# First attention scores inside the last value tile, seven places for output weights, and some of VectorE's work in another order

## The diff under test

Four edits. (1) In the last value tile TensorE computes half 0, then the scores of attention unit 0, then half 1; ScalarE evicts that tile in two halves, and the second block of unit 1's scores waits for the second. (2) The output weights get seven places: the three of before and four over the keys' tile `kT`, loaded from the last unit's scores on. (3) VectorE does the last state update after the key weights' last low part, scales the second delta output after the first key tile's keys, and makes the value weights' low parts in key tiles 2 to 5 where it was 0 to 3; the key weights' quarter 2 is one step earlier in the order. (4) SyncE issues the store of the convolution's rows and the third latent tile ahead of its wait for the state.

```diff
 HALVED = ("kx", "vx", "ks", "yy", "st")
 N_SLOT = 3
+N_OUT = 7
 N_RAW = 3
...
             [("f3", 2), ("kx", 0), ("vx", 0)], [("f3", 3)],
             tile(0), [("qs", 0)], tile(1), [("qk", 0)], tile(2), [("qk", 1)], tile(3) + [("qe", 0)], tile(4), tile(5), tile(6)]
-    late += [[("ks", NT - 1), ("on", 0)], [("yy", NT - 1), ("uk", 0), ("ul", 0), ("oo", 1), ("uk", 1)], [("st", NT - 1)], [("uk", 2), ("uk", 3), ("on", 1)]]
+    late += [[("ks", NT - 1), ("on", 0)], [("yy", NT - 1), ("uk", 0), ("ul", 0), ("oo", 1), ("uk", 1)], [("st", NT - 1), ("uk", 2)], [("uk", 3), ("on", 1)]]
     total = NQC + NG
...
     qn, qr = (x.rearrange("p (h n) -> p h n", n=QW) for x in (qall[:, 0:H * QW], qall[:, H * QW:]))
     kT = at(A0, H, T)
+    w_late = [at(A0 + 2 * T * i, KD, 256) for i in range(N_OUT - N_SLOT)]
     krT = at(QS, T)
...
     WH, WL = ([at(W0 + 2048 + 2048 * s + 1024 * part, KD, P, dt=F32R) for s in range(2)] for part in range(2))
     wq = [at(W0 + 2048 * s, KD, 256) for s in range(N_SLOT)]
+    w_places = [wq[(i + 2) % N_SLOT] for i in range(N_SLOT)] + w_late
     gate_rows = at(W0 + 6144, 4, 256)
...
     s_xt = sem("inverse_tile_ready")
     s_q = [sem(f"query_weights_loaded_{i}") for i in range(N_SLOT)]
+    s_vh = sem("last_value_half_ready")
     s_qf = sem("first_query_weights_loaded")
...
         return 6 if t == 2 else 2 * (t % 2)
 
+    NX = 2 + H
+
     out_banks = PS[:, 6:8].rearrange("p b (h n) -> p (b h) n", h=H // 2)
...
             for to, lo in parts:
                 sp.dma_start(wq[(i - 1) % N_SLOT][:, :, to:to + width], source[:, :, lo:lo + width]).then_inc(s_q[i % N_SLOT], 16)
+        sp.dma_start(o["conv"], edge[:, :, :]).then_inc(s_so, 16)
+        sp_latent(sp, 2)
         sp.wait_ge(s_S, 2 * NT)
         sp.dma_start(o["delta"], S).then_inc(s_so, 16)
-        sp.dma_start(o["conv"], edge[:, :, :]).then_inc(s_so, 16)
-        sp_latent(sp, 2)
         sp_latent(sp, 3)
...
         sp.dma_start(xq, a["x"].rearrange("(k p) n -> p k n", p=P)[:, :, T - TQ:T]).then_inc(s_xq, 16)
         for i in range(1, 12):
-            if i >= N_SLOT:
-                sp.wait_ge(s_oc, 2 * (i - N_SLOT + 1))
+            if i == N_SLOT:
+                sp.wait_ge(s_sc, NX)
+            if i >= N_OUT:
+                sp.wait_ge(s_oc, 2 * (i - N_OUT + 1))
             sp_out_weights(sp, i)
...
     def sp_out_weights(sp, i):
         name = ("w_o_dn", "w_o_mla", "w_out")[i // 4]
-        sp.dma_start(wq[(i + 2) % N_SLOT], a[name][0].rearrange("(k p) n -> p k n", p=P)[:, :, 256 * (i % 4):256 * (i % 4) + 256]).then_inc(s_w[i % N_SLOT], 16)
+        sp.dma_start(w_places[i % N_OUT], a[name][0].rearrange("(k p) n -> p k n", p=P)[:, :, 256 * (i % 4):256 * (i % 4) + 256]).then_inc(out_loaded(i)[0], 16)
+
+    def out_loaded(i):
+
+        place = i % N_OUT
+        if place < N_SLOT:
+            return s_w[place], 16 * (i // N_OUT + 1)
+        if place < 2 * N_SLOT:
+            return s_raw[place - N_SLOT], 16 * (len(range(place - N_SLOT, 2 * H, N_RAW)) + i // N_OUT + 1)
+        return s_qf, 32 + 16 * (i // N_OUT + 1)
 
...
                     last = pe.matmul(PS[:, 2 * (t % 2) + half], l[:, t % 2, r], u[:, r, 512 * half:512 * half + 512],
                                      start=(r == 0 and begin), stop=(r == KR - 1 and l is LH and u is uh))
+            if done is s_vp and t == NT - 1 and half == 0:
+                last.then_inc(s_vh, 1)
+                pe_scores(pe, 0)
         last.then_inc(done, 1)
...
 
 
-    NX = 2 + H
-
     def pe_scores(pe, x):
         if x == 0:
             pe.wait_ge(s_nq, 4)
             pe.wait_ge(s_msk, 80)
-            pe.wait_ge(s_vv, NT)
+            pe.wait_ge(s_vv, NT - 1)
         if x >= 2:
             pe.wait_ge(s_ex, x - 1)
         for b in range(2):
+            if x == 1:
+                pe.wait_ge(s_vv, NT + b)
             keys = slice(512 * b, 512 * b + 512)
...
 
     def pe_attention(pe):
-        pe_scores(pe, 0)
         for x in range(NX + 1):
...
 
         stage, i = n // KD, n // 2
-        pe.wait_ge(s_w[i % N_SLOT], 16 * (i // N_SLOT + 1))
+        pe.wait_ge(*out_loaded(i))
         if n >= 4:
...
             if n == 2 * KD:
                 pe.wait_ge(s_or, n - KD + k + 1)
-            last = pe.matmul(PS[:, n % 4, 0:TQ], wq[(i + 2) % N_SLOT][:, k, P * (n % 2):P * (n % 2) + P], rhs[:, k], start=(k == 0), stop=(k == KD - 1))
+            last = pe.matmul(PS[:, n % 4, 0:TQ], w_places[i % N_OUT][:, k, P * (n % 2):P * (n % 2) + P], rhs[:, k], start=(k == 0), stop=(k == KD - 1))
         last.then_inc(s_oc, 1)
...
                         x = act.activation(heads, own, ACT.Copy)
                     x.then_inc(s_rh, 1)
+            if t == NT - 1:
+                act.wait_ge(s_vh, 1)
+                act.activation(V[:, t, 0:512], PS[:, 2], ACT.Copy).then_inc(s_vv, 1)
+                act.wait_ge(s_vp, NT)
+                act.activation(V[:, t, 512:D], PS[:, 3], ACT.Copy).then_inc(s_vv, 1)
+                continue
             act.wait_ge(s_vp, t + 1)
...
         if kind == "uk":
             dve_split_u(dve, t)
+            if t == 3:
+                dve_item(dve, ("st", NT - 1))
 
...
         dve.tensor_tensor(scale, r, qst[0:n, 0, t], ALU.mult)
         dve.drain()
+        if t == 0:
+            dve_out_scale(dve, t)
+
+    def dve_out_scale(dve, t):
+
+        n, scale = (QA, QB)[t], osm[0:(QA, QB)[t], 4]
         dve.tensor_tensor(ON[t][0:n], ON[t][0:n], scale.unsqueeze(2).to_broadcast([n, H, P]), ALU.mult).then_inc(s_onn, 1)
...
             dve.tensor_tensor(kn.rearrange("p (h n) -> p h n", h=H), PS[:, 2 * (t % 2):2 * (t % 2) + 2].rearrange("p b (h n) -> p (b h) n", h=4),
                               r.unsqueeze(2).to_broadcast([P, H, HD]), ALU.mult).then_inc(s_kn, 1)
+            if t == 0:
+                dve_out_scale(dve, 1)
             if t in (1, 2):
                 dve_delta_out(dve, t - 1)
-            if t < 4:
-                dve_split_u(dve, 4 + t)
+            if 2 <= t < 6:
+                dve_split_u(dve, 2 + t)
         dve_query_norms(dve)
...
             elif kind == "qc":
                 dve_query_conv(dve, i)
-            elif kind != "Q":
+            elif kind != "Q" and (kind, i) != ("st", NT - 1):
                 dve_item(dve, (kind, i))
```

## What the kernel has to compute

```python
def _layer(x, c, pos, conv_buf, s0, past_ckv, past_kr, p):
    ...
    o_a, conv_new, s_new = _deltanet(qkv_raw, beta_raw, alpha_raw, conv_buf, s0, p)
    o_b, ckv_new, kr_new = _mla(q_raw, ckv_raw, kr_raw, pos, past_ckv, past_kr, p)
    u_a = o_a * jax.nn.silu(z_a)
    u_b = o_b * jax.nn.silu(z_b)
    merged = jax.nn.sigmoid(g_a) * (u_a @ p['w_o_dn']) + jax.nn.sigmoid(g_b) * (u_b @ p['w_o_mla'])
    y = x + gate[:, None, :] * (merged @ p['w_out'])

def _mla(...):
    ...
    k_nope = _rms((ckv_all @ p['w_uk']).reshape(B, Tk, MLA_HEADS, QK_NOPE), p['k_nope_norm'])
    v = (ckv_all @ p['w_uv']).reshape(B, Tk, MLA_HEADS, V_HEAD)
    ...

def _attend(qn, qr, qpos, kn, kr, v, kpos):
    s = jnp.einsum('bqhd,bkhd->bhqk', qn, kn) + jnp.einsum('bqhd,bkd->bhqk', qr, kr)
    s = s.astype(jnp.float32) * (QK_HEAD ** -0.5)
    mask = (kpos[None, :] // CHUNK) <= (qpos[:, None] // CHUNK)
    s = jnp.where(mask, s, -jnp.inf)
    pr = jax.nn.softmax(s, axis=-1).astype(v.dtype)
    return jnp.einsum('bhqk,bkhd->bqhd', pr, v)
    # _deltanet: per tile of tokens a recurrent state S, S = S * decay + kd^T @ vnew; o = _rms(o)
```

## The kernel as it stood

| | before |
|---|---|
| median of 3 runs | 775.0 us (771.12, 775.0, 795.65) |
| profiled execution | 769.41 us |
| span of its slowest core (2) | 767.5 us; the eight cores 760.4 to 767.5 |
| granted TensorE clock by core | 0.973 to 0.989 |
| busy: TensorE, its weight loads, VectorE, ScalarE, GpSimd | 93%, 79%, 59%, 37%, 11% |
| key tiles, value tiles, attention, output (TensorE, from the timeline) | 543.6, 599.5, 651.6, 722.2 us on |

### Its profile

One profiled execution on the slowest core, in us unless ns is written; L12 is line 12 of the kernel. 1 busy time (PEld: TensorE's weight loads), 2 busy tenths in 40 slices (PEclk: granted clock), 3 DMA queues, 4 the chain that ended last, 5 costly groups with the idle time before them and its releaser, 6 DMA issues.

```text
span 767.5 us, 13737 instructions; the slowest of 8 cores (760.4 to 767.5 us)
## 1 busy us (share of the span) xinstructions
PE 715.2 (93%) x5311; PEld 605.2 (79%) x5311; DVE 451.7 (59%) x1107; ACT 285.6 (37%) x474; POOL 86.6 (11%) x101
## 2 busy tenths in 40 slices
PE   3489899999999999989989999999999999999998
PEld 0158898887887888989979999997777777366997
DVE  0654777666598898578635235565787733556222
ACT  4256333733264244111324532445554434333100
POOL 0165122010011010030000000010221121000000
PEclk9989999999999999999969999999999999999999
DMA  8991223231125365599947331117441120400295
GB/s 258 292 291 59 73 80 114 76 99 47 29 71 131 74 144 129 166 249 270 222 100 221 98 111 56 56 56 247 143 157 41 49 96 1 139 1 1 76 273 174
DMA packets 114224, 95.37 MB, mean 124 GB/s; under 512 B 29472, under 2 KB 106656, under 8 KB 113904
## 3 DMA queue, kind: packets, MB, share of 16 engines
q1 hardware_dynamic: 111424, 84.84, 39.8%
q0 software_dynamic: 2736, 9.67, 3.8%
HBM read 87.52 MB, written 6.97 MB: 123 GB/s over the span
## 4 chain that ended last, share of the span: by engine, by line
PE 72%; DVE 11%; DMA 6%; SPq 3%; issue 3%; ACT 3%; DVEq 2%; ACTq 0%
PE PS L804 20%; PE PS L831 12%; PE PS L1010 7%; PE PS L1148 4%; PE PS L791 4%; DMA region<-in_w_in 2%; PE PS L947 2%; PE PS L951 2%; PE PS L1111 2%; SPq L678 2%; PE PS L1083 2%; PE PS L945 1%; DMA region<-in_w_ada 1%; PE PS L775 1%; PE PS L874 1%
## 5 line engine op out<-in xcount | busy, mean ns | idle before, releaser
L804 PE MATMUL PS<-region,region 128*128 128x512 f32 x768 | 178.0, 391 | 1.2 <-DVE region L1556 1.2
L804 PEld LDWEIGHTS PS<-region,region 128*128 128x128 f32 x768 | 143.1, 188 | 32.7 <-issue 1.7
L831 PE MATMUL PS<-Hq,region 128*128 128x133 f32 (+1 forms) x832 | 106.5, 289 | 3.5 <-DMA region<-in_w_in 3.5
L831 PEld LDWEIGHTS PS<-Hq,region 128*128 128x128 f32 x832 | 102.9, 199 | 4.8 <-DMA region<-in_w_in 4.1
L1010 PE MATMUL PS<-region,region 128*128 128x512 f32 x384 | 92.4, 395 | 3.7 <-DVE region L1807 2.0
L1010 PEld LDWEIGHTS PS<-region,region 128*128 128x128 f32 x384 | 70.6, 188 | 21.7 <-issue 5.3
L1565 DVE SCALAR_TENSOR_TENSOR region<-PS,tab,region 128x1023 f32<-128x1023 f32 (+2 forms) x48 | 61.5, 1282 | 3.6
L1148 PE MATMUL PS<-region,region 128*128 128x133 f32 x384 | 45.3, 277 | 1.3 <-DMA region<-in_w_out 0.8
L1148 PEld LDWEIGHTS PS<-region,region 128*128 128x128 f32 x384 | 44.3, 189 | 1.9 <-DMA region<-in_w_out 1.0
L791 PE MATMUL PS<-region,region 128*128 128x296 f32 x240 | 35.1, 307 | 1.5 <-ACTq L1207 1.5
L2019 POOL TENSOR_TENSOR region<-region,region 128x512 fp32r<-128x512 f32 x16 | 22.9, 1437 | 117.7 <-ACT region L1426 117.7
(11 more groups left out here) (309 smaller groups left out, 1124.4 us busy)
## 6 DMA issues: line engine op xcount, KB each, us to landing
region<-in_w_in SPq DMA_DIRECT2D x19, 1024.0 KB, 7.1
region<-in_w_in SPq DMA_DIRECT2D x26, 512.0 KB, 6.0
region<-in_w_ada SPq DMA_DIRECT2D x16, 512.0 KB, 10.2
region<-in_x SPq DMA_DIRECT2D x8, 512.0 KB, 10.8
region<-scratch_gcum POOLq DMA_DIRECT2D x8, 512.0 KB, 5.2
region<-in_w_ada SPq DMA_DIRECT2D x4, 1024.0 KB, 5.4
region<-scratch_latT SPq DMA_DIRECT2D x16, 256.0 KB, 2.7
region<-in_w_o_dn SPq DMA_DIRECT2D x4, 1024.0 KB, 7.9
```

Of the source, the lines that this page charges most:

```text
L804: last = pe.matmul(PS[:, 2 * (u % 2) + b], w[u % 2][:, k], x[:, k, 512 * b:512 * b + 512], start=(k == 0 and first), stop=(k == KD - 1 and ...
L831: x = pe.matmul(PS[:, query_bank(n), 0:HQ - lo], w[:, k], Hq[:, k, lo:HQ], start=(k == 0), stop=(k == KD - 1))
```

## Expected

TensorE was taken as the bound, busy 93% of the span, with only short gaps to win. 2.4 + 1.9 + 1.3 = 5.6 us took 775.0 to 769.4, lowered to 768.0 us for two quicker executions; range 762 to 774.

## On the chip

About level: a run takes 0.31% less time than it did.

The changed kernel takes 771.1 us (median of 20 runs) against 773.76 us before (20 runs): ratio 0.9969, 95% interval 0.9957 to 0.998, or 2.4 us less. The prediction's terms add up to 5.6 us. (Executions that the chip disturbed, up to 858 us, are outside the ratio.)

The account below looks back on a forecast made before the run.

Parts of the forecast that it names:

- the first term: Key tiles: reordered VectorE work removes most of TensorE's waits for scaled keys (2.0 us) and a low part (0.9); 2.4 us won.
- I take 2.4 of the 2.9 us as won: Key tiles: of TensorE's waits, 2.0 us for scaled keys and 0.9 us for a low part, 2.4 us would go.
- the scaling of the second delta output: Key tiles, VectorE: about 1.2 us of work was to come behind work that TensorE waits for.
- The low parts of the value weights: Key tiles, VectorE: 1.22 us each, to leave the first two key tiles for tiles 4 and 5, where VectorE has slack.
- The forecast price: Key tiles: VectorE's total work is unchanged, so the second delta output's transposes may wait some 0.5 us more.
- Start of attention: Attention's start: the 1.2 us eviction wait goes, the 1.3 us wait for first probabilities shrinks; 1.9 of 2.5 us won.
- Output: Output projections: four more weight tiles, loaded from the end of the scores on, remove waits of 0.5 and 0.8 us: 1.3 us.
- The counter-case: Later state store holds back value weights; ScalarE stalls, squares and keys come late by 5 us or more; then 778 us.
- The base: Whole kernel: start from 775.0 us; two quicker executions before (771.1, 769.4) make the typical level a little lower.

## Review

### Why the prediction was wrong

The prediction said 768.0 us (762 to 774), by three terms: 2.4 us in the key tiles, 1.9 at the start of attention, 1.3 in the output. The time, 771.1 us against 773.76, fell in the range and went the forecast way, but the range also holds the time before, so that says little: the gain was 2.4 us (ratio 0.9969, 0.9957 to 0.998) where the terms add up to 5.6. What is missing lies in the first term, which had the wrong sign: 2.4 us were to be won and 1.8 were lost. The other two held: 2.1 us for 1.9, and up to 2.2 us for 1.3.

- **Main cause: the new order on VectorE lost 1.8 us in the key tiles.** From the first key product to the sums of the query squares TensorE took 62.4 us before and 64.0 to 64.3 us after on six of eight cores. With the order of before put back and the other edits kept, it took 62.4 us on every core, and the kernel 769.25 us, ratio to before 0.9956 (0.9938 to 0.9975). With only the last state update put back it took 62.2 us, so its move is what lost the time.
- **The failed step: "I take 2.4 of the 2.9 us as won".** It took each wait of TensorE in the key tiles (0.94, 1.08 and 0.78 us among them) as a price of its own. They stand in a row. With the first gone, TensorE was ready for key tile 2 at 11.8 us after the first key product and not at 13.0, which is the wait of 0.94 us and some 0.3 us that its products lose by the break. But the scaled keys that this tile waits for came 0.2 us later than before (they end 14.2 us after the first key product, 14.0 before): the wait grew from 1.08 to 2.58 us. The wait of 0.78 us, ahead of key tile 5, did not go either (1.07 us after).
- **Why the keys were no sooner.** The prediction had the scaling of the second delta output, 1.2 us, off their path, and so it was. Two things took that back. The state update had been done while ScalarE wrote the high parts that VectorE needed next; it now stood behind the last low part, which itself waited 0.59 us for ScalarE, and was still ahead of the scaled keys, so that the small instructions ahead of the keys began 4.6 us after the first key product and not 4.2. And one of them, 128 by 8 elements, took 1.18 us for 0.17, because it now fell on an instruction of 1.29 us on GpSimd, which began 7.4 us after the first key product and not 8.65, as TensorE no longer waited. With GpSimd's instruction held back it took 0.17 us and TensorE's wait fell to 1.58 us. With the state update alone put back the waits were 0.93, 0.82 and 0.80 us and the stretch 62.2 us. So what the other moves of the first term won was 0.2 us (62.4 to 62.2): VectorE was ready sooner, but then waited 0.57 us for ScalarE's square of tile 0, which comes behind TensorE's own wait of 0.93 us.
- **What the prediction did not have at all: the clock.** TensorE's waits in the stretch grew by only 0.3 us (3.31 to 3.65 us, core 2 before and core 4 after). The rest is that TensorE, after one wait of 2.58 us, was granted 0.66 of its clock for 4.4 us, part of the time at the lower level of 1.2 GHz, so that twelve products took 4.36 us for 3.0. On the one core whose clock did not fall behind the same wait the stretch was 62.7 us. Ten useless products in the gap kept the grant at 1.00 and cut the stretch to 62.6 to 62.8 us.
- **The low parts of the value weights**, said to leave busy tiles for slack ones, were neutral: with them alone put back the stretch was 64.1 to 64.3 us on six cores, as with the change. The forecast price, some 0.5 us more of waiting by the second delta output's transposes, was not paid: that wait was 0.35 us before and is not in the rows of core 4 after.
- **Start of attention: right.** 1.9 us were forecast, 2.06 measured (114.44 to 112.38 us up to the gate's products). The wait for the eviction went, and that for the first probabilities fell from 1.3 to 0.3 us; it did not vanish, and as forecast the eviction of the last value half (658.57 us) and the table load (1.28 us) stood ahead of the first Exp (660.48 us).
- **Output: the waits went, and the gain was more than forecast.** 1.3 us were forecast, from one core's waits for weights (0.5 and 0.8 us on core 2). They are not in the rows after, and the part took 42.1 us on all cores. Before it took 44.3 us on that core, so that 2.2 us were won there. It took 42.4 us on the two cores that showed no such wait, and 44.3 on one that waited 1.7 us at once. About 0.3 us of the 0.9 beyond the forecast is what cores without a wait gained too; the rest was not traced.
- **The counter-case**, that the state's later store would hold the value weights and with them the squares, did not come. ScalarE did wait 4.0 us for those weights (1.9 before), but the square behind them waited another 1.9 us for VectorE's scaled keys anyway.
- **The base.** 768.0 was also set 1.4 us under 775.0 less 5.6 because two executions were quicker; over 20 runs the median before is 773.76 us.

### What to carry to other kernels

Waits of one engine that stand in a row are not a sum to be won: follow the one that comes next, ask whether what it waits for gets sooner by as much, and write down each instruction that now stands ahead of it, GpSimd's beside it too. Work put off on VectorE is free only if it goes behind all that TensorE waits for; here the state update went behind one such instruction and stayed ahead of the next, and left a place where it had cost nothing. On TensorE one long gap can be dearer than two short ones of the same sum, since the clock may fall behind it.

### What the runs showed of the hardware

- Some VectorE instructions stand still while one of GpSimd's runs: a product of 128 by 8 elements took 1.18 us for 0.17 and ended within 0.02 us of GpSimd's; sums of 128 by 1024 elements (one input) kept their 1.22 us, one begun 0.05 us ahead of the GpSimd instruction and one, in the kernel before, 0.11 us behind its start. The Trainium skill, page "SBUF — State Buffer", section "SBUF: two separate sides", says that the two engines share one pair of ports by an exclusive lock, and that this bears on a VectorE instruction in a two-port mode, and on one with two inputs in SBUF against a GpSimd instruction that reads SBUF. The trace agrees: the slow one (osm and qst) has two such inputs, the sums have one. With the state update put back, an instruction with one input (TENSOR_SCALAR, 128 by 8) took 0.59 us for 0.17 and ended 0.03 us after GpSimd's, which began at 555.98 us and took 1.30; no run shows whether it ran in a two-port mode.
- The grant fell behind a gap of 2.58 us on seven of eight cores in the changed kernel (core 7 had 1.00 and 3.01 us for its twelve products), on all eight with the value weights' low parts put back (2.58 to 2.60 us), and behind one of 1.6 us on six of eight with GpSimd's instruction held back. How deep it fell differs too: the twelve products took 4.3 to 4.6 us on six cores of the changed kernel and 5.46 us on one. Behind gaps of 0.94 and 1.08 us, or with the gap filled, no core lost time in this stretch. Why two or one of eight escape was not tried. Core 7 of the changed kernel:

```profile
557.83 3.01 PE L1027 MATMUL PS<-region,region 128*128 128x512 f32 x12 [2.58 <-DVE region L1840]
```

- In the kernel with GpSimd's instruction held back, which ran on another chip than the four of the other experiments, the grant also fell in the output part with TensorE busy all the time (0.83 and 0.89 in stretches of 10 us, 1.8 to 2.5 us lost by core); no gap stood ahead of it. The six profiled executions of the other kernels do not show it.
